# Half of a modulation vector computed at the end of a middle stage instead of in the first one

**Profile.** The page is one execution under the profiler, slowest core; times in us unless marked ns, Lnnn a source line. Parts: engine busy times, 40 slices in busy tenths (PEclk is TensorE's granted clock), DMA queues, the critical chain, the costliest instruction groups (busy, mean ns, idle before and its releaser), DMA issues. The chain is left out here.

```text
span 2740.1 us, 38664 instructions
## 1 busy us (share of the span) xinstructions
PE 2275.9 (83%) x11447; PEld 1784.9 (65%) x11448; DVE 1494.5 (55%) x1827; ACT 1157.4 (42%) x1602; POOL 1124.8 (41%) x976
## 2 busy tenths in 40 slices
PE   6789968988969999985799922999999999999920
PEld 2258846666858787875688812777877877777720
DVE  1221125766158777787222251856657676677739
ACT  1422226666134444443111112654556465566524
POOL 1531221111056666666222224543454345454545
PEclk9889989999989999987899956999999999999965
DMA  8956833433667878643334324677667687788648
GB/s 297 355 213 232 288 140 140 156 135 125 241 214 248 289 252 298 211 163 139 118 133 140 110 70 123 248 281 277 227 255 253 248 319 279 272 291 289 254 156 350
DMA packets 320474, 604.71 MB, mean 221 GB/s; under 512 B 21983, under 2 KB 144983, under 8 KB 314858
## 3 DMA queue, kind: packets, MB, share of 16 engines
q1 hardware_dynamic: 278458, 449.07, 47.4%
q0 software_dynamic: 32688, 120.68, 11.8%
q10 hardware_dynamic: 9216, 33.56, 3.0%
HBM read 456.38 MB, written 146.85 MB: 220 GB/s over the span
## 5 line engine op out<-in xcount | busy, mean ns | idle before, releaser
L2139 ACT ACTIVATE e_w_hi<-e_raw 128x2048 fp32r<-128x2048 f32 x192 | 358.3, 1909 | 158.9 <-issue 62.0
L2200 DVE TENSOR_TENSOR e_w_lo<-e_raw,e_w_hi 128x2048 fp32r<-128x2048 f32 x128 | 363.6, 2878 | 105.1 <-ACT e_w_hi L2139 104.8
L2107 POOL TENSOR_TENSOR e_w_lo<-e_raw,e_w_hi 128x2048 fp32r<-128x2048 f32 x64 | 328.2, 5149 | 136.2 <-ACT e_w_hi L2139 129.8
L1613 PE MATMUL fill_ps<-h_slice,fill_w 128*128 128x512 f32 x864 | 229.1, 413 | 0.0
L1185 POOL TENSOR_TENSOR keys<-keys,blocks 128x256 f32<-128x256 f32 x160 | 140.2, 896 | 146.7 <-PE h_bank L1550 127.8
L1613 PEld LDWEIGHTS fill_ps<-h_slice,fill_w 128*128 128x128 f32 x864 | 161.6, 195 | 42.3 <-issue 1.5
L2285 PE MATMUL e_gate_ps<-e_w_hi,e_x_hi 128*128 128x512 f32 x384 | 162.3, 423 | 16.6 <-issue 12.9
L1550 PE MATMUL h_bank<-queries,keys 64*128 64x128 f32 x1536 | 119.4, 298 | 45.8 <-DVE score L1442 23.7
L2285 PE MATMUL e_gate_ps<-e_w_lo,e_x_hi 128*128 128x512 f32 x384 | 154.4, 402 | 0.0
L2285 PE MATMUL e_up_ps<-e_w_lo,e_x_hi 128*128 128x512 f32 x384 | 154.3, 402 | 0.0
L2285 PE MATMUL e_up_ps<-e_w_hi,e_x_hi 128*128 128x512 f32 x384 | 154.2, 402 | 0.0
(11 more groups left out here) (350 smaller groups left out, 4975.0 us busy)
## 6 DMA issues: line engine op xcount, KB each, us to landing
e_raw<-in_expert_w_gate SPq DMA_DIRECT2D x128, 512.0 KB, 6.3
e_raw<-in_expert_w_up SPq DMA_DIRECT2D x128, 512.0 KB, 7.9
e_raw<-in_expert_w_down SPq DMA_DIRECT2D x64, 1024.0 KB, 6.7
h_slice<-hh SPq DMA_DIRECT2D x80, 512.0 KB, 5.1
fill_w<-w SPq DMA_DIRECT2D x36, 1024.0 KB, 6.9
ada<-in_ada_w SPq DMA_DIRECT2D x12, 2048.0 KB, 13.8
ybuf<-e_y ACTq DMA_DIRECT2D x48, 512.0 KB, 6.9
hh<-h_st POOLq DMA_DIRECT2D x32, 512.0 KB, 6.8
```

The costliest lines, as they stand in the source:

```text
L1613: mm = pe.matmul(fill_ps[u % 2][:], f_w[u % 3][:, k, a, :], hs[:, k, b, :], start=(k == 0 and term == 0), stop=(k == KD - 1 and term == 2))
L2107: pool.tensor_tensor(w_lo[p][:], raw[p][:], w_hi[p][:].bitcast(F32), ALU.subtract).then_inc(lo_done[p], 1)
L2139: nc.scalar.activation(w_hi[p][:], raw[p][:], ACT.Copy).then_inc(hi_done[p], 1)
L2200: dve.tensor_tensor(w_lo[p][:], raw[p][:], w_hi[p][:].bitcast(F32), ALU.subtract).then_inc(lo_done[p], 1)
```

**Starting point.**

| | us |
|---|---|
| median of 3 runs | 2749.37 (2747.3 to 2754.95) |
| the profiled execution | 2742.26, span 2740.1 |
| first stage, to the first issue of the next one | 0 to 169.4 |
| tail of `mix_scans`, first to last projection matmul | 685.8 to 757.2 |
| first issue of the stage after `mix_scans` | 765.6 |
| busy in the whole span: TensorE, VectorE, ScalarE, GpSimd | 2275.9, 1494.5, 1157.4, 1124.8 |
| one VectorE SCALAR_TENSOR_TENSOR of 128x2048 f32, mean of 12 | 2.48 |

**Computes.**

```python
cond = jax.nn.silu(c)                                   # (1, 1024)
mod = (cond @ ada_w[l] + ada_b[l])[:, None, :]          # ada_w: 1024 x 6144
sh_mix, sc_mix, g_mix, sh_ffn, sc_ffn, g_ffn = jnp.split(mod, 6, axis=-1)
h = rms_norm(x, norm_mix_w[l]) * (1.0 + sc_mix) + sh_mix
x = x + g_mix * hybrid_mixer(h, ...)
h = rms_norm(x, norm_ffn_w[l]) * (1.0 + sc_ffn) + sh_ffn
x = x + g_ffn * hierarchical_moe(h, ...)
...
return rms_norm(x, final_norm_w)
```

**Modification.** The first stage handles chunks 0 to 5 only. `cond` becomes a persistent buffer, and the gate's bias row is put into `gates[:, 1, :]` there by two matmuls and two copies. In the tail of `mix_scans` GpSimd loads chunks 6 to 11 in halves of 1 MB into the buffers I, T, xc and a2. VectorE multiplies each of the 8 slices of a chunk by its column of `cond` and sums them in place (`ada_parts`). TensorE adds up the 128 partitions by one fp32 matmul with a matrix of ones (`replicate`), whose result stands in every partition. VectorE takes columns out of it with the identity and a reduction, or adds it to the gate (`ada_finish`).

```diff
+ADA_EARLY = ADA_CHUNKS // 2
...
-            rounds(sp, ADA_CHUNKS // 3, ada_chunks)
+            rounds(sp, ADA_EARLY // 3, ada_chunks)
...
+            for q in range(2):
+                dve.wait_ge(fin_ps, q + 3)
+                dve.tensor_copy(g["gates"][:, 1, q * BANK:(q + 1) * BANK], bank[5 + q][:]).then_inc(cols_sb, 1)
...
-                if i == 3:
-                    columns(1)
-                for n in (4 + 2 * i, 5 + 2 * i):
-                    modulation(n)
+                if i == 0:
+                    for n in (4, 5):
+                        modulation(n)
...
+        ada_half = [x.rearrange("p (j n) -> p j n", n=BANK) for x in (I[:], T[:], xc[:], a2)]
+        part = lambda n: O[:, n % 2 * BANK:(n % 2 + 1) * BANK]
+        diag = O[:, 2 * BANK:3 * BANK].rearrange("p (k n) -> p k n", n=P)
...
+            def late_ada(n):
+
+                for half in range(2):
+                    b = n % 2 * 2 + half
+                    if n >= 2:
+                        pool.wait_ge(ada_used[b], n // 2)
+                    pool.dma_start(ada_half[b], t["ada_w"][0].rearrange("(p j) n -> p j n", j=KD)[
+                        :, half * 4:half * 4 + 4, (ADA_EARLY + n) * BANK:(ADA_EARLY + n + 1) * BANK]).then_inc(ada_in[b], 16)
+
             for s in range(TAIL + 1):
                 work = chunks_of(s)
                 if s == TAIL:
+                    pool.wait_ge(scanned, 2 * TOK_CHUNKS)
+                    pool.wait_ge(summed, TOK_CHUNKS)
+                    pool.wait_ge(pre_root, 2 * TOK_CHUNKS)
+                    late_ada(0)
+                    late_ada(1)
                     for m in range(CT):
                         if m + 2 < len(work):
                             minus(*work[m + 2])
                         pool.wait_ge(u_ev, m + 1)
                         pool.tensor_scalar(quarter(m), quarter(m), lbt[:, 3, m:m + 1], lbt[:, 2, m:m + 1],
                                            ALU.mult, ALU.add).then_inc(u_aff, 1)
+                    for n in range(2, LATE):
+                        late_ada(n)
                     continue
...
+            def ada_parts(n):
+
+                c = Chain(dve, ada_chain, 7 * n)
+                if n == 0:
+                    dve.wait_ge(lru_stored, 16 * CT)
+                if n >= 2:
+                    dve.wait_ge(ada_rep, n - 1)
+                for j in range(KD):
+                    b, w = n % 2 * 2 + j // 4, ada_half[n % 2 * 2 + j // 4][:, j % 4, :]
+                    if j % 4 == 0:
+                        dve.wait_ge(ada_in[b], 16 * (n // 2) + 16)
+                    if j == 0:
+                        ins = dve.tensor_scalar(part(n), w, g["cond"][:, 0:1], None, ALU.mult)
+                    else:
+                        ins = dve.scalar_tensor_tensor(out=part(n), in0=w, scalar=g["cond"][:, j:j + 1], in1=part(n),
+                                                       op0=ALU.mult, op1=ALU.add)
+                    if j == KD - 1:
+                        ins.then_inc(ada_sum, 1)
+                        dve.wait_ge(ada_sum, n + 1)
+                        dve.sem_inc(ada_used[b], 1)
+                    else:
+                        c.link(ins)
+                        if j % 4 == 3:
+                            dve.sem_inc(ada_used[b], 1)
+
+            def ada_finish(n):
+
+                dve.wait_ge(ada_rep, n + 1)
+                if n < 4:
+                    rc = Chain(dve, raw_chain, n)
+                    rc.link(dve.tensor_tensor(diag, gate_ps[n % 2][:].rearrange("p (k n) -> p k n", n=P),
+                                              g["ident"][:].unsqueeze(1).to_broadcast([P, CT, P]), ALU.mult))
+                    dve.tensor_reduce(mod_raw[:, n * CT:(n + 1) * CT], diag, AX, ALU.add).then_inc(ada_out, 1)
...
+                else:
+                    half = g["gates"][:, 1, (n - 4) * BANK:(n - 3) * BANK]
+                    dve.tensor_tensor(half, half, gate_ps[n % 2][:], ALU.add).then_inc(ada_out, 1)
...
                     keys(*work[2])
+                    ada_parts(0)
                     update(work[1][0])
+                    ada_parts(1)
                     update(work[2][0])
+                    for n in range(2, LATE):
+                        ada_finish(n - 2)
+                        ada_parts(n)
+                    ada_finish(LATE - 2)
+                    ada_finish(LATE - 1)
                     continue
...
+            def replicate(n):
+
+                pe.wait_ge(ada_sum, n + 1)
+                if n >= 2:
+                    pe.wait_ge(ada_out, n - 1)
+                pe.matmul(gate_ps[n % 2][:], g["ones"][:], part(n), start=True, stop=True).then_inc(ada_rep, 1)
...
                     for u in range(8):
                         stream_unit(u)
+                        if u >= 5:
+                            replicate(u - 5)
...
+                        if k in (1, 3, 5):
+                            replicate(3 + k // 2)
                     continue
```

More of the change, by code:

```diff
@@ L81, in phase_modulate @@
         bank = [ctx.enter_context(nc.psum_tensor(f"m_bank{i}", [P, BANK], F32)) for i in range(8)]
-        cond = sb("cond", [P, KD])
+        cond = g["cond"]
         cond_in = sb("cond_in", [P, KD])
@@ L88, in phase_modulate @@
         ada = [sb(f"ada{i}", [P, KD, BANK]) for i in range(3)]
-        mod_raw = sb("mod_raw", [P, 2, 16])
+        mod_raw = sb("mod_raw", [P, 1, 16])
         shift = sb("shift_mix", [P, KD])
@@ L259, in _ @@
                                       shift[:, k:k + 1], ALU.mult, ALU.add).then_inc(h_dve, 1)
-                if i == 3:
[L261 to L267, removed]
-                for n in (4 + 2 * i, 5 + 2 * i):
-                    chunk_out(n)
+                if i == 0:
+                    for n in (4, 5):
+                        chunk_out(n)
         @block.tensor
@@ L279, in _ @@
                           start=True, stop=True).then_inc(fin_ps, 1)
+            for q in range(2):
+                pe.wait_ge(cols_sb, q + 2)
+                pe.matmul(bank[5 + q][:], g["ones"][HEAD:HEAD + 1, :], bias_row[:, D + q * BANK:D + (q + 1) * BANK],
+                          start=True, stop=True).then_inc(fin_ps, 1)
             pe.wait_ge(rep_done, 1)
@@ L288, in modulation @@
                 pe.wait_ge(ada_in[n % 3], n // 3 * 16 + 16)
-                pe.wait_ge(*((cols_sb, 3) if n < 2 else (chunk_sb, n - 1)))
+                pe.wait_ge(*((cols_sb, 5) if n < 2 else (chunk_sb, n - 1)))
                 if q < 4:
@@ L335, in persistent @@
         cols=sb("cols", [P, P]), gates=sb("gates", [P, 2, D]), final_w=sb("final_w", [P, D]),
-        shift_ffn=sb("shift_ffn", [P, KD]), scale_ffn=sb("scale_ffn", [P, KD]), route_bias=sb("route_bias", [1, ROUTES]), lbt=sb("lbt", [P, 4, CT]),
+        cond=sb("cond", [P, KD]), shift_ffn=sb("shift_ffn", [P, KD]), scale_ffn=sb("scale_ffn", [P, KD]), route_bias=sb("route_bias", [1, ROUTES]), lbt=sb("lbt", [P, 4, CT]),
     )
@@ L610, in mix_scans @@
         TAIL = TOK_CHUNKS
+        LATE = ADA_CHUNKS - ADA_EARLY
+        ada_half = [x.rearrange("p (j n) -> p j n", n=BANK) for x in (I[:], T[:], xc[:], a2)]
+        part = lambda n: O[:, n % 2 * BANK:(n % 2 + 1) * BANK]
+        diag = O[:, 2 * BANK:3 * BANK].rearrange("p (k n) -> p k n", n=P)
+        mod_raw = O[:, 3 * BANK:3 * BANK + 2 * KD]
+        ada_in, ada_used = [sem(f"late_ada_in{i}") for i in range(4)], [sem(f"late_ada_used{i}") for i in range(4)]
+        ada_chain, ada_sum, ada_rep, ada_out, raw_chain = (sem(n) for n in (
+            "late_chain", "late_sum", "late_rep", "late_out", "late_raw"))
         block = ctx.enter_context(nc.Block())
@@ new lines, in ada_finish @@
+            def ada_finish(n):
[5 more added lines that the diff above has]
+                    dve.tensor_reduce(mod_raw[:, n * CT:(n + 1) * CT], diag, AX, ALU.add).then_inc(ada_out, 1)
+                    dve.wait_ge(ada_out, n + 1)
+                    if n == 1:
+                        dve.tensor_tensor(g["shift_ffn"][:], mod_raw[:, 0:KD], g["cols"][:, 24:32], ALU.add)
+                    if n == 3:
+                        rc = Chain(dve, raw_chain, 4)
+                        rc.link(dve.tensor_tensor(g["scale_ffn"][:], mod_raw[:, KD:2 * KD], g["cols"][:, 32:40], ALU.add))
+                        dve.scalar_tensor_tensor(out=g["scale_ffn"][:], in0=g["scale_ffn"][:], scalar=1.0,
+                                                 in1=g["cols"][:, V_NORM_FFN:V_NORM_FFN + KD], op0=ALU.add, op1=ALU.mult)
+                else:
+                    half = g["gates"][:, 1, (n - 4) * BANK:(n - 3) * BANK]
+                    dve.tensor_tensor(half, half, gate_ps[n % 2][:], ALU.add).then_inc(ada_out, 1)
```

**Effect.** Run time stayed within half a per cent, up by 0.37%.

The changed kernel took 2758.82 us (median of 12 runs) against 2747.49 us for the kernel before in the same rounds: a ratio of 1.0037, 95% interval 1.0024 to 1.0051, so it is slower by about 10 us. The profiled execution took 2757.28 us, its span is 2755.2 us (before: 2742.26 and 2740.1).

A forecast was written before the change was run, and what follows sets the result against it. The prediction took the kernel as stages between barriers, with TensorE bounding the middle stage's tail. 2749.4 - 11 (first stage) + 11 (tail) = 2749 us, no measurable change, range 2738 to 2761.

The forecast's parts named there:

- That the change acts at two ends only: Whole kernel, stages with barriers between: the change acts only at the ends of the first and middle stages, -11 and +11 us.
- The first stage saves 11 us: First stage: fourth token chunk at about 130.5 us, last store near 150, end near 158; about 11 us saved.
- The second reason for the gain: End of first stage: the feed-forward gate matmuls, ending at 167.7 us, leave; the last store's landing sets the end, near 158.
- TensorE bounds the tail and six replicating matmuls cost 6 us: Middle stage's tail: TensorE, busy 71.24 of 72 us, stays the bound; six replicating matmuls add about 6 us.
- 12 us of transfers do not fit, and the tail grows by 10 to 12 us: Middle stage's tail: added weights need 35 us, 23 are left; part hides behind the next stage; +10 to +12 us, matmuls included.
- The strongest way to slower: Tail: new transfers delay streamed weights and each other, TensorE stands still, +22 us, 2760 us; slower by over 0.3%: chance 0.24.

**Why the prediction of no change was wrong.**

The main cause: the tail of the scans stage lost 13.1 us and the shorter first stage gave back only 6.9, where the prediction had put both at 11. That is 6.2 us of loss in the two traces. The second cause is the mixer chunks stage behind the tail, which the change does not touch and the prediction put at nothing: it took 7.2 us longer, at a lower granted clock of TensorE. The other stages differ by 1.7 us together, less than two traces of the unchanged kernel differ in a single one of them (3.3 us in the output stage).

The timed kernels fit this. With the tail as changed and the first stage as before, the kernel took 1.0064 times the kernel before; with the small preparations of the change but no work moved, 1.0018. The difference, 0.0046 or 12.6 us, is the tail's cost, beside 13.1 in the traces. The changed kernel stands at 1.0037, so its shorter first stage is worth 0.0027 or 7.4 us, beside 6.9. What is left of the measured 10.2 us are the 5.0 us of the kernel with the preparations alone (0.5 to 9.6). That these three add up to 10.2 proves nothing, as they are differences of the same three ratios; what supports them is that the first two agree with the traces. Each difference has the intervals of two ratios in it, some 7 us either way. The traces are steadier for the tail alone: 92.5 to 92.9 us in the four with the whole of the moved work, 79.8 to 79.9 in the six without any.

- **That the change acts at two ends only:** right for the work, but the prediction counted nothing for the stages that the edit leaves alone, and one of them took 7.2 us more. See the bullet on the mixer chunks stage below.
- **The first stage saves 11 us: the step that was most wrong; 6.9 measured.** The prediction took the pace of the last token chunk (23.5 us) for all, because the least modulation traffic was left there, and so put the fourth chunk at 130.5 us and the last store near 150. They came at 136.05 and 155.4. Taking the modulation away shortened the three periods between the chunks only from 27.1, 29.2 and 23.5 us to 26.7, 27.2 and 22.3. In the second chunk ScalarE waited 8.54 us for a 512 KB store, and in the kernel before, with modulation traffic, it had waited 8.11 us for the store at the same place; in all eleven traces this wait is 7.1 to 9.2 us. GpSimd had issued the store 2.35 us after its own 2 MB load of the tokens, and in the 9 us that hold the wait the transfers were busy 0.97 of the time at 342 GB/s, with no modulation weights among them. The last period is the short one in both kernels, and it is the one without such a load. So the modulation traffic did not set the slow periods. That the token load does is what the traces suggest; no run moved that load. The second reason for the gain was right: the gate's matmuls that closed the stage are gone, and the next stage begins 7.1 us after the last store is issued instead of 11.7.
- **TensorE bounds the tail and six replicating matmuls cost 6 us: right.** With the loads left out and everything else kept, the tail's matmuls spanned 77.5 us against 71.4 before the change, 6.1 us. The six matmuls are about 4.7 us of it, at nearly 0.8 us each, and 0.66 us is a wait for a sum of VectorE, whose passes took 0.75 us and not 0.6.
- **12 us of transfers do not fit, and the tail grows by 10 to 12 us: right in mechanism, a little small in size; 13.1 measured.** The transfers' share went from 0.68 to 0.99. With the loads put back the span of the tail's matmuls went from 77.5 to 84.4 us, so they cost 6.9 us. The prediction named what would be late (the streamed weights and the sums); first it was the store of projection tiles, 12.7 us from issue to landing where it had been 4.6. ScalarE stood idle 16.65 us until it landed, where its waits had been 5 to 6 us, and the transposed keys for TensorE are copied behind. With that copy put ahead of the wait TensorE's 5.08 us were gone, but it then waited 5.05 us for 4 MB of weights, and the span was 84.2 us. Two things that the prediction named did not show: TensorE did not wait for a sum once the loads were there, and nothing of the moved work hid behind the next stage, as VectorE's last pass over the moved weights began at 753.6 us and the next stage, behind its barrier, at 770.3. The Trainium skill, DMA: Bandwidth & Descriptors, section "Issuing engines are not separate DMA queues", says that transfers started by ScalarE, SyncE or GpSimd run on the same 16 DMA engines and interleave. The trace agrees: with GpSimd's weight loads SyncE's stores took longer to land.
- **Not in the sum at all: the mixer chunks stage, untouched, takes 559.5 us instead of 552.3.** Its instructions are the same; TensorE's granted clock is at 1.2 GHz for 129.4 us of it instead of 112.0. The moved work is not needed for this: with none of it, but with the change's small preparations (the gate's bias row copied in the first stage, three waits of GpSimd, the semaphores, `cond` persistent), the stage took 562.3 us and the kernel 1.0018 times its time before (1.0002 to 1.0035). The semaphores alone (551.9 us) and the persistent `cond` alone (552.0 us) do not bring it. A second trace of the kernel before shows 555.8 us, so part is chance, and every figure for this stage is from one execution of a kernel. But the four traces without the bias row and the waits lie at 551.9 to 555.8 us and the seven with them at 559.5 to 563.0. What in the bias row's preparation or the waits turns the clock is open; the two were not run apart.
- **The strongest way to slower** was given as 2760 us, by TensorE standing still several times and the tail growing by 22 us. The measured 2758.8 us lies near it by luck. The transfers did delay each other, but the tail grew by 13 us; the rest came from a smaller gain ahead and a lower clock behind.

**What to carry to other kernels.**

Before work is moved into a stage because an engine has room there, add up the share of the transfers too. Here it went from 0.68 to 0.99, in-order engines stood still behind what landed late, and removing one such wait only uncovered the next. What a stage gains when work leaves it is the wait that ended last there; a slow period must first be shown to come from that work (here the wait of 8.11 us in the slow period was still 8.54 us without it). A difference of 0.3% also has to be looked for in stages that the edit does not touch, with more than one trace of each kernel: two traces of the unchanged one differ by 13.4 us.

**What was not expected of the hardware.**

- Matmuls in a busy stretch drop to half speed for a few us: the same two groups took 1.93 and 3.38 us instead of 1.16 and 2.57, after a wait of 1.24 us that was 1.25 us where they ran at full speed. The stretches at the low clock add up to 101 to 136 us of the mixer chunks stage in eleven traces, and the stage's time follows them roughly (552.0 us with 101.4, 562.3 with 135.6). The Trainium skill, TensorE: Matmul & The Clock Gate, section "What's actually happening", says that the clock gate has two levels, 1.2 and 2.4 GHz, set by how busy TensorE has lately been. The trace agrees on the two levels; the rows do not show what set the lower one here, where the work and the wait ahead were the same.
- After TensorE's wait of 5.08 us in the tail eight products took 2.05 us instead of 1.05 and a unit of 24 matmuls 7.49 us instead of 5.84, and the granted clock of that stretch was 0.66: standing still cost a further 2.5 us or so.
- In the tail with the moved loads, at a transfer share of 0.99, a 256 KB store of projection tiles took 12.7 us to land instead of 4.6 (medians of twelve), while the two 4 MB loads went only from 16.4 to 20.0 and from 14.3 to 17.4 us.
- Issuing was held up too: the longest issue of such a store by SyncE took 6.82 us instead of 1.22, and everything that SyncE had to issue behind it, the last 4 MB of weights among them, started later.
